# High halves among the convolution norm's squares and silus, a reordered first recurrence head, and x's first quarter multiplied on arrival

**Profiler page.** One profiled execution on the slowest core, in us unless ns is written; L12 is line 12 of the kernel. 1 busy time (PEld: TensorE's weight loads), 2 busy tenths in 40 slices (PEclk: granted clock), 3 DMA queues, 4 the chain that ended last, 5 costly groups with the idle time before them and its releaser, 6 DMA issues.

```text
span 2284.5 us, 28704 instructions
## 1 busy us (share of the span) xinstructions
PE 2254.2 (99%) x10202; PEld 1813.5 (79%) x10202; DVE 1225.3 (54%) x1819; ACT 866.7 (38%) x1088; POOL 863.8 (38%) x188
## 2 busy tenths in 40 slices
PE   8999999899999999999999999999999999999998
PEld 6788887687888887788887888887777787888887
DVE  6999988466232236778866232236555413232233
ACT  5353454423121224666554222224555523221223
POOL 3444454443444444233224444444311233444442
PEclk9999999999999999999999999999999999999999
DMA  5222322323322223121122322222211132222322
GB/s 191 93 92 97 99 91 83 120 93 102 100 91 99 97 92 92 56 74 55 55 74 97 100 92 92 92 92 65 79 32 37 37 92 93 92 93 92 100 91 103
DMA packets 230277, 200.75 MB, mean 88 GB/s; under 512 B 12736, under 2 KB 225344, under 8 KB 229952
## 3 DMA queue, kind: packets, MB, share of 16 engines
q1 hardware_dynamic: 226944, 194.38, 26.7%
q10 hardware_dynamic: 3264, 5.44, 0.7%
HBM read 195.60 MB, written 4.19 MB: 87 GB/s over the span
## 4 chain that ended last, share of the span: by engine, by line
PE 57%; DVE 1%; ACT 0%; issue 0%; DVEq 0%; ACTq 0%
PE ps L1624 10%; PE ps L1625 10%; PE ps L1626 10%; PE ps L1657 5%; PE ps L1658 5%; PE ps L1659 5%; PE ps L1930 2%; PE ps L2122 2%; PE ps L2099 2%; PE ps L2100 2%; PE ps L2111 1%; PE ps L1633 0%; PE ps L1634 0%; PE ps L1635 0%; PE ps L1949 0%; PE ps L2084 0%
## 5 line engine op out<-in xcount | busy, mean ns | idle before, releaser
L507 POOL TENSOR_TENSOR w_lo<-raw,w_hi 128x2048 fp32r<-128x2048 f32 x184 | 863.6, 4693 | 1392.8 <-ACT w_hi L521 1382.2
L521 ACT ACTIVATE w_hi<-raw 128x2048 fp32r<-128x2048 f32 x183 | 349.7, 1911 | 680.7 <-PE ps L1626 439.2
L1624 PE MATMUL ps<-XH,w_hi 128*128 128x512 f32 x1136 | 450.0, 396 | 0.0
L1626 PE MATMUL ps<-XH,w_lo 128*128 128x512 f32 x1136 | 448.8, 395 | 0.0
L1625 PE MATMUL ps<-XL,w_hi 128*128 128x512 f32 x1136 | 448.7, 395 | 0.0
L1625 PEld LDWEIGHTS ps<-XL,w_hi 128*128 128x128 f32 x1136 | 212.9, 187 | 52.9 <-issue 0.7
L1624 PEld LDWEIGHTS ps<-XH,w_hi 128*128 128x128 f32 x1136 | 212.9, 187 | 52.5 <-issue 0.7
L1626 PEld LDWEIGHTS ps<-XH,w_lo 128*128 128x128 f32 x1136 | 212.9, 187 | 52.1
L1275 DVE TENSOR_TENSOR X<-X,ps 128x512 f32 x72 | 49.6, 689 | 339.7 <-PE ps L1626 176.7
L695 ACT ACTIVATE FH<-tmp 128x512 f32 (+1 forms) x96 | 60.8, 634 | 372.2 <-DVE tmp L1261 372.2
L1261 DVE SCALAR_TENSOR_TENSOR tmp<-ps,rst 128x512 f32<-128x512 f32 x96 | 66.3, 691 | 250.7 <-PE ps L1626 233.6
(11 more groups left out here) (363 smaller groups left out, 3613.5 us busy)
## 6 DMA issues: line engine op xcount, KB each, us to landing
raw<-in_mlp_w_down SPq DMA_DIRECT2D x68, 512.0 KB, 4.2
raw<-in_w SPq DMA_DIRECT2D x64, 512.0 KB, 4.0
raw<-in_mlp_w_up SPq DMA_DIRECT2D x64, 512.0 KB, 4.5
raw<-in_w_in SPq DMA_DIRECT2D x56, 512.0 KB, 4.5
raw<-in_mla_w_o SPq DMA_DIRECT2D x16, 512.0 KB, 5.0
raw<-in_w_b_out SPq DMA_DIRECT2D x16, 384.0 KB, 4.2
raw<-in_w_a_out SPq DMA_DIRECT2D x8, 512.0 KB, 4.3
raw<-in_w_o SPq DMA_DIRECT2D x8, 512.0 KB, 3.9
```

The source lines that it names most:

```text
L507: pool.tensor_tensor(w_lo[:, s], raw[:, s], w_hi[:, s].bitcast(F32), ALU.subtract)\
L521: act.activation(w_hi[:, s], raw[:, s], ACT.Copy).then_inc(hi_done, 1)
L1624: pe.matmul(dst, his[k], xh[k], start=start and k == 0, stop=False)
L1626: mm = pe.matmul(dst, los[k], xh[k], start=False, stop=stop and k == n - 1)
```

**Timings so far.**

| what | before |
|---|---|
| time, median of 3 runs | 2284.08 us (2283.68 to 2285.28) |
| profiled execution, its own time / span of the trace | 2286.33 us / 2284.5 us |
| TensorE (PE) busy | 2254.2 us, 99% of the span |
| VectorE (DVE) busy | 1225.3 us, 54% |
| ScalarE (ACT) busy | 866.7 us, 38% |
| GpSimd (POOL) busy | 863.8 us, 38% |
| mean granted TensorE clock | 0.996 of full speed |

**Reference program.**

```python
# first block
h = rms_norm(x, g_mix)
z = h @ w_in + b_in                      # 1024 -> 7168
va, ga, xb, gb, sa, sb = split(z)
u = causal_depthwise_conv(va * sigmoid(ga), conv_a_w, conv_a_b)   # 31 taps
u = silu(layer_norm(u, ln_g, ln_b))
y_a = u @ w_a_out
v = rg_lru(causal_depthwise_conv(xb, conv_b_w, conv_b_b), ...)
y_b = (v * gelu(gb)) @ w_b_out           # 1536 -> 1024
x = x + (sigmoid(sa) * y_a + sigmoid(sb) * y_b) @ w_o
x = x + square(relu(rms_norm(x, g_mlp) @ w_1)) @ w_2
x = rms_norm(x, g_final)
# second block, first mixer: 8 heads of 128
q = silu(xn @ w_q); forget = lb + (1 - lb) * sigmoid(xn @ w_f)
k = 1 - forget;     v = xn @ w_i;   gate = silu(xn @ w_g)
# per chunk of tokens: scores = sum over d of q * k * exp(b_t - b_s), b = cumsum(log forget)
# o = (q * exp(b)) @ state + scores @ v ; state is carried from chunk to chunk
o = rmsnorm(o, g_norm) * gate
# then w_o, an MLP, latent attention (16 heads), a second MLP, a final norm
```

**Change tried.** The change reorders instructions within engines and leaves the arithmetic as it was. On ScalarE, the splits of four chunks go between the squares and silus of the convolution norm instead of behind them, and TensorE's sum of the squares moves from the fifth chunk of `w_b_out` to the sixth. In the first recurrence head, VectorE makes the values ahead of the keys, and puts the first two masked copies and the next head's gates between the decayed products; ScalarE splits one chunk ahead of the exponentials. At the start TensorE turns and multiplies two of x's eight tiles before it turns the others, ScalarE takes these two ahead of the first chunk's second half, and SyncE holds the second chunk's load until x's third quarter is there.

```diff
--- before.py
+++ after.py
@@ -409,6 +409,8 @@
             for c, (kind, i) in enumerate(Z_ORDER):
                 if c == 0:
                     continue
+                if c == 1:
+                    sp.wait_ge(x_in[2], 16)
                 if kind == "band":
                     load_band(c, c % 2, i)
                 else:
@@ -535,11 +537,12 @@
             act.wait_ge(halves, 2)
             act.sem_inc(raw_in[0], 16)
             act.activation(w_hi[:, 0, 0:1024], raw[:, 0, 0:1024], ACT.Copy).then_inc(s_("w_first"), 1)
-            act.wait_ge(raw_in[0], 32)
-            act.activation(w_hi[:, 0, 1024:2048], raw[:, 0, 1024:2048], ACT.Copy).then_inc(hi_done, 1)
             act.wait_ge(gains_in, 16)
             act.sem_inc(s_("z_evac"), 4)
             for k in range(KD):
+                if k == 2:
+                    act.wait_ge(raw_in[0], 32)
+                    act.activation(w_hi[:, 0, 1024:2048], raw[:, 0, 1024:2048], ACT.Copy).then_inc(hi_done, 1)
                 act.wait_ge(s_("x_turned"), k + 1)
                 act.activation(XHU[:, k], ps[:, X_BANKS[k]], ACT.Copy, scale=col("g_mix", k)).then_inc(s_("xu_hi"), 1)
             split_hi(1, 1)
@@ -651,9 +654,12 @@
                 if k >= 3:
                     act.wait_ge(s_("xc_add"), max(k - 3, 1))
                 act.activation(tmp[:, k % 3], CO[:, k], ACT.Square).then_inc(s_("xc_sq"), 1)
-            split_hi(c + 4, 0)
+                if k == 2:
+                    split_hi(c + 4, 0)
+                if k == 5:
+                    split_hi(c + 5, 1)
             act.preload_act_table_set(LN_EXP)
-            split_hi(c + 5, 1)
+            split_hi(c + 6, 0)
             act.wait_ge(s_("var_mm"), 1)
             act.activation(rst[:, 0], ps[:, 7], ACT.Ln, bias=col("eps"), scale=1.0 / D).then_inc(s_("ln_inv"), 1)
             act.wait_ge(s_("ln_inv"), 1)
@@ -661,11 +667,12 @@
             for k in range(KD):
                 act.wait_ge(s_("ln_y"), k + 1)
                 act.activation(CO[:, k], CO[:, k], ACT.Silu, bias=col("ln_b", k)).then_inc(s_("ln_u"), 1)
-            split_hi(c + 6, 0)
+                if k == 3:
+                    split_hi(c + 7, 1)
             for k in range(KD):
                 act.wait_ge(s_("ln_u"), k + 1)
                 act.activation(XH[:, k], CO[:, k], ACT.Copy).then_inc(s_("uh_done"), 1)
-            for j in range(5, KD):
+            for j in range(6, KD):
                 split_hi(c + j + 2, j % 2)
             c = FIRST["ya"]
             for j in range(4):
@@ -772,12 +779,12 @@
                 act.preload_act_table_set(LN_EXP)
                 act.wait_ge(s_("hf_done"), h + 1)
                 act.activation(HF[:], HF[:], ACT.Ln).then_inc(s_("h_ln"), 1)
+                if first:
+                    split_hi(c + 3, 1)
                 act.wait_ge(s_("h_scan"), h + 1)
                 act.activation(HEB[:, n], HF[:], ACT.Exp).then_inc(s_("h_eb"), 1)
                 act.wait_ge(s_("h_kd_arg"), h + 1)
                 act.activation(HKD[:, n], HKD[:, n], ACT.Exp).then_inc(s_("h_kd_e"), 1)
-                if first:
-                    split_hi(c + 3, 1)
                 for l in range(len(LEVELS)):
                     act.wait_ge(s_("h_arg"), 14 * h + 2 * l + 2)
                     act.activation(HE[:, l], HE[:, l], ACT.Exp).then_inc(s_("h_e"), 1)
@@ -987,11 +994,11 @@
 
                 dve.tensor_copy(X[:, k], ps[:, X_BANKS[k]]).then_inc(s_("x_fm"), 1)
 
-            for k in range(4):
+            for k in range(2):
                 low_half(k)
             for k in (0, 1):
                 keep_x(k)
-            for k in range(4, KD):
+            for k in range(2, KD):
                 low_half(k)
             for k in range(2, KD):
                 keep_x(k)
@@ -1437,10 +1444,10 @@
                     dve.tensor_copy(XH[:, 6 + s, half * 256:half * 256 + 256], w[:, s, 7 * 256:8 * 256])\
                         .then_inc(s_("h_kept"), 1)
 
-            def head_dve(h, n, more=True):
-                if more:
+            def head_dve(h, n, more=True, first=False):
+                if more and not first:
                     gates_dve(h + 1)
-                levels_dve(h, range(4))
+                levels_dve(h, range(2 if first else 0, 4))
                 if more:
                     floor_dve(h + 1)
                 else:
@@ -1480,15 +1487,24 @@
             scan_dve(0)
             to_end_dve(0, 0)
             decays_dve(0, range(len(LEVELS)))
+            dve.wait_ge(halves, half_at(c + 1, 1))
+            dve.tensor_tensor(HVF[:], ps[:, 3], HR[:], ALU.mult).then_inc(s_("h_vf"), 1)
             keys_to_end_dve(0, 0)
             decayed_dve(0, 0, range(1), last=False)
-            rest_dve(0, 0)
-            decayed_dve(0, 0, range(1, len(LEVELS)))
-
+            dve.tensor_tensor(HGATE[:, 0], ps[:, 2], HR[:], ALU.mult).then_inc(s_("h_g0"), 1)
+            decayed_dve(0, 0, range(1, 2), last=False)
+            levels_dve(0, (0,))
+            decayed_dve(0, 0, range(2, 3), last=False)
+            levels_dve(0, (1,))
+            dve.wait_ge(s_("h_eb"), 1)
+            dve.tensor_tensor(HQD[:, 0], HQ[:], HEB[:, 0], ALU.mult).then_inc(s_("h_qd"), 1)
+            gates_dve(1)
+            decayed_dve(0, 0, range(3, len(LEVELS)), last=False)
+
+            head_dve(0, 0, first=True)
             with dve.Fori(0, HEADS_H // 2 - 1) as i:
                 for n in range(2):
-                    head_dve(2 * i + n, n)
-            head_dve(6, 0)
+                    head_dve(2 * i + n + 1, 1 - n)
             head_dve(7, 1, more=False)
 
             sum_scaled("hwo", 2, (s_("ho_done"), HEADS_H), "n_mlp1", "mlp_norm_2", banks=range(KD),
@@ -1688,10 +1704,10 @@
                         if k == KD - 1:
                             mm.then_inc(halves, 1)
 
-            for k in range(4):
+            for k in range(2):
                 turn_x(k)
             first_hi(range(2))
-            for k in range(4, 6):
+            for k in range(2, 6):
                 turn_x(k)
             first_hi(range(2, 4))
             for k in range(6, KD):
@@ -1773,7 +1789,7 @@
                         pe.wait_ge(s_("conv"), KD * (TAPS_A + 1))
                         pe.wait_ge(s_("mu_add"), KD - 1)
                         pe.matmul(ps[:, 7], ones[:], rst[:, 0], start=True, stop=True).then_inc(s_("mu_mm"), 1)
-                    if (j, k) == (4, 6):
+                    if (j, k) == (5, 2):
                         pe.wait_ge(s_("xc_add"), KD - 1)
                         pe.wait_ge(s_("mu_done"), 1)
                         pe.matmul(ps[:, 7], ones[:], rst[:, 0], start=True, stop=True).then_inc(s_("var_mm"), 1)
```

**Predicted.** TensorE was taken to bound the kernel, busy 2254.2 of 2284.5 us, so only its idle time and the low clock after it could be won. Terms 9.3 + 8.0 + 0.5 = 17.8 us gave 2266.3 us, range 2263.0 to 2271.5.

**Effect.** Change in run time: -0.29%.

| what | before | after |
|---|---|---|
| time, median | 2284.22 us (8 runs, 2283.68 to 2285.28) | 2277.71 us (8 runs, 2276.07 to 2278.50) |
| ratio to before, with 95% interval | | 0.9971 (0.9960 to 0.9982) |
| profiled execution, its own time / span | 2286.33 / 2284.5 us | 2278.05 / 2276.5 us |
| TensorE busy | 2254.2 us | 2252.5 us |

A forecast was written before the change was run, and what follows sets the result against it.

The forecast's parts named there:

- Convolution norm: Fifth chunk's split, moved behind the third square, ends its low half before TensorE asks: 4.6 + 1.6 + 3.1 = 9.3 us gained.
- The fear that splits between squares and silus would make TensorE wait: Mid-norm splits block ScalarE, the norm comes late, TensorE waits and falls to half clock in both stages: 2286 us; slower 0.01.
- Start: At the kernel's start, multiplying x's first quarter early fills part of 4.0 us of waiting: 0.5 us gained.
- First head: First recurrence head: earlier masks and split remove about 8.0 of 8.25 us of waits and half clock.

**Why the prediction was wrong.**

The direction was right, by what the convolution norm gave. But 17.8 us were forecast and 6.5 us came: the time, 2277.71 us, lies outside the range of 2263.0 to 2271.5 us, and one of the three terms, the first recurrence head, had the wrong sign.

The main cause of the measured outcome: the convolution norm gave the gain, and the reordered first recurrence head gave none, because the low halves of weights that GpSimd makes there and VectorE's operations with two operands in the state buffer exclude one another. With the head alone put back to the old order the kernel took 2275.85 us, against 2277.71 with it and 2284.28 before the change. With the new head kept and only 64 of 2048 columns made of two of these low halves, it took 2269.20 us. So the two collisions cost the changed kernel 8.5 us.

- Convolution norm, forecast 9.3 us. Right: from the first product with `w_b_out` to the first with `w_a_out` TensorE took 68.91 us after and 78.44 before, 9.53 us less. Both waits went, and the stretch that had run at 0.56 of the clock ran at 1.00. A low half ran beside VectorE's sum of squares here too, and held one addition for 4.55 us (399.87 us). ScalarE's next squares stood idle for it, but TensorE didn't, as it takes the sum only at 415.2 us. The fear that splits between squares and silus would make TensorE wait was not borne out: it has no wait in this stage.
- Start, forecast 0.5 us. About right: 0.36 us by the traces. TensorE begins its products at 9.36 us instead of 12.62, but the first eight come about 0.43 us apart, later ones 0.23 us, the other six tiles of x have still to be turned, and the second chunk's low half starts at 21.34 instead of 21.66 us. By medians norm and start together gave 8.4 us where 9.8 were forecast; the traces say 9.9.
- First head, forecast 8.0 us gained, measured 1.9 us lost by medians and 1.5 us by the traces. This is the step that failed: "the split goes ahead of the exponentials. About 8.0 of these 8.25 us go." It counted the old waits (1.4 us for the values, 1.0 for a low half, 3.0 for the masked scores) and the low clock behind them as removed by the new order, and took the earlier split as free. The split let GpSimd start its low half, 4.9 us long, at 918.87 us, beside the second of fourteen level arguments on VectorE. This one took 4.84 instead of 0.42 us, the values stand behind them in VectorE's queue, and TensorE waited 4.6 us for them where it had waited 1.4. With that low half cut short the wait was 0.3 us and the kernel took 2272.33 us. The next low half ran into the second head's scan, 3.25 us instead of 1.23; TensorE waited 2.0 us ahead of the outputs, and with this one cut short too, 0.4 us. Behind both waits TensorE ran 3.76 us at 0.50 and 4.24 us at 0.60 of its clock, some 3.6 us lost. Together the new waits and the low clock come to 10.1 us, the old ones to 8.3.
- The collision was in the trace of before, and there already TensorE paid for it. The low half took 7.81 us instead of 4.6, and one product of decays took 3.56 us instead of 0.42:

```profile
931.37 7.81 POOL L507 TENSOR_TENSOR w_lo<-raw,w_hi 128x2048 fp32r<-128x2048 f32 x1 [12.69 <-ACT w_hi L521]
...
934.71 0.69 DVE L1409 TENSOR_TENSOR HVF<-ps,HR 128x512 f32<-128x512 f32 x1
...
935.90 3.56 DVE L1426 TENSOR_TENSOR HE<-HE,HK 128x256 f32<-128x256 f32 x1
939.39 0.41 DVE L1427 TENSOR_TENSOR HE<-HE,HQ 128x256 f32<-128x256 f32 x1
...
946.22 1.97 PE L1930 MATMUL ps<-HE 128*128 128x64 f32 x8 [3.02 <-DVE HP L1361]
```

The values weren't held, as VectorE read them and the gate from PSUM while GpSimd worked. But from the held product to the masked copy that ends TensorE's 3.0 us wait VectorE works without a gap of more than 0.13 us, so its 3.1 us of hold come whole at that copy; and the low half, 3.2 us late, ends at 939.18 us, where TensorE's 1.1 us wait for it ends. By this trace most of these two waits, which the prediction put down to the order of VectorE's work, were the same collision; an estimate from these rows is that about 1 us of the 3.0 would be left without it. With the old head put back the same pair shows again, a product of 3.55 us and a wait of 3.0. No run has the old order with this low half cut short, so what the new order is worth by itself isn't shown.
- Not the place of the split alone: put back behind the exponentials, with VectorE's new order kept, the kernel took 2275.98 us. Now the keys were held, 4.41 us, and TensorE waited 3.7 us for them. Nor ScalarE's 1.9 us split itself, which stood where it was in the kernel of 2272.33 us.

The Trainium skill, "SBUF — State Buffer", section "Who interferes with whom", says that a VectorE instruction with two inputs in the state buffer (SBUF) contends with a GpSimd instruction that reads SBUF, and that a VectorE instruction with at most one SBUF input, outside the two-port modes, does not contend. By the same page of the Trainium skill, section "SBUF: two separate sides", whichever of the two starts first keeps the ports they share for the whole instruction, and the other is blocked fully. The traces agree: with two such inputs 4.84 us instead of 0.42, to just behind the end of the low half, and with the old head 0.69 us as ever for the values, which read PSUM, beside a running low half.

What stays open is some 1.5 us of the 8.0 us between the two traces, against 6.5 us between the medians. The profiled execution of before was itself 2 us above its median. A part may be TensorE's clock: with the old head put back, the same 3.0 us wait was followed by a low stretch of 3.7 us at 0.55, in the trace of before by 5.7 us at 0.50, which is 1.2 us more.

**What to carry to other kernels.**

When a producer is moved forward, follow what it sets off on the next engine: here ScalarE's split sets off 4.6 us of GpSimd, and during it VectorE stands at its first operation with both operands in the state buffer. Place such a GpSimd operation beside VectorE work that reads PSUM, as the values do, or where VectorE's result has slack, as in the convolution norm. Look in the trace of before for single instructions that take several times the median of their group; they mark the collision before a change moves it. And before a wait is put down to the order of an engine's work, look whether an operation ahead in that engine's queue was held: here 3.1 us of hold stood ahead of a wait of 3.0 us.

**What the runs showed of the hardware that was not expected.**

- Who of the two engines goes first is not plain. GpSimd's low half was held behind a run of VectorE operations with two operands in the state buffer, without a break between them, for 3.2 us with the old head (7.80 us instead of 4.6) and for 1.9 us with the split alone put back (6.53 us), and got in behind a single one, 0.3 us, in the changed kernel (4.91 us). No run here shows what decides it.
- A wait of about the same length does not cost the same clock each time. The 2.0 us wait ahead of the outputs was followed by 4.24 us at 0.60 of the clock in the changed kernel; the 2.5 us wait at the same place, with one low half cut short, by none, as the stretch around it shows (length, busy us, granted clock, DMA share, GB/s; the wait ends at 947.43 us):

```profile
943.00:950.00 7.00, 4.54 (x27) 1.00 0.54 150
```

The half-clock stretch behind a wait is thus a price that may or may not be paid, and a sum that counts it whole, as the prediction's did, can come out too high.
